# Reordering ScalarE, VectorE and TensorE work around three stage borders of a hybrid decoder layer

## What was changed

1. In the first seven-product step, ScalarE copies the first product's bank out before the sixth operand's upper part and before the splits of the fourth sums (t4), which move behind the second product's; VectorE's last sums of h come after the first six lower parts, and its splits of t4 and the pair sums behind the eighth.
2. In the down products, the additions of three terms stand one pair earlier, between the two lower parts of a pair. The four last late modulation tiles are used two pairs later; their loads are issued at the same pairs as before.
3. In the mixer, the first key rotation's three instructions are spread over columns 3 to 5 instead of standing together at column 2, the query latent is normed at column 7 instead of 4, x is copied out before the second latent's copy, the second latent's total stands within the latent queries, its spread directly behind the first scores, its inverse before the query rotation, and its scaling before the first maxima.

```diff
-LATE_AT = [9, 12, 16, 19]
+LATE_AT = [11, 14, 18, 21]
...
-                if n - 3 in LATE_AT:
+                if n - 1 in LATE_AT:
                     load_lates(1)
...
                     mm.then_inc(ready, 1)
+                    if at_col == 0:
+                        latent_total(1)
...
             scores(0)
-            latent_total(1)
+            spread(LAT_STD_AT + 1)
             absorbed_queries()
             turn_latent(0)
             scores(1)
-            spread(LAT_STD_AT + 1)
             turn_latent(1)
...
                 silu(1, 3)
-                split_sums(2, (gu_ready, 4 + 2))
                 op_hi_part(4)
-                op_hi_part(5)
...
                         copy_result(i, j, (A11, S1, S2, S3).index(m))
+                    if i == PLAIN and p == 0:
+                        op_hi_part(5)
                     op_hi_part(base + p + RING)
+                    if i == PLAIN and p == 1:
+                        split_sums(2, (gu_ready, 4 + 2))
...
                         act.activation(qa_tok[:], ps[:, 1, :], ACT.Copy).then_inc(qa_copied, 1)
+                for j in range(2):
+                    act.wait_ge(x_turned, j + 1)
+                    act.activation(x_tok[:, half(j)], ps[:, 5 + j, :], ACT.Copy).then_inc(x_tok_done, 1)
...
                 empty_latent(1)
-                for j in range(2):
-                    act.wait_ge(x_turned, j + 1)
-                    act.activation(x_tok[:, half(j)], ps[:, 5 + j, :], ACT.Copy).then_inc(x_tok_done, 1)
-
...
                 op_lo_part(3)
-                first_sums(range(SUMS_AT[3] + 1, SUMS_AT[4]))
                 multiply(1, 1, 1, 3)
                 op_lo_part(4)
                 op_lo_part(5)
-                split_sums(2)
-                pair_sums(1)
+                first_sums(range(SUMS_AT[3] + 1, SUMS_AT[4]))
...
                     op_lo_part(base + p + RING)
+                    if i == PLAIN and p == 1:
+                        split_sums(2)
+                        pair_sums(1)
...
-                    if late == 0 and term in (A12, S2, S1):
+                    op_lo_part(down_op(n, 0))
+                    if late == ITERS - 1 and TERMS[t] in (A12, S2, S1):
 
                         for s in range(SETS):
-                            added(term, 0, s)
-                    op_lo_part(down_op(n, 0))
+                            added(TERMS[t], 0, s)
                     op_lo_part(down_op(n, 1))
...
                 def between(c):
-                    if c == 2:
-                        rotate_keys(0)
-                    if c == 4:
-                        normed_query_latent()
+                    if 3 <= c < 6:
+                        rotate_keys(0, c - 3)
                     if c == 6:
                         invert(LAT_STD_AT)
+                    if c == 7:
+                        normed_query_latent()
...
                 latent(0)
-                rotate_keys(1)
+                for part in range(3):
+                    rotate_keys(1, part)
+                invert(LAT_STD_AT + 1)
                 rotate_queries()
-                invert(LAT_STD_AT + 1)
...
                 dve.wait_ge(mixer_landed, 32)
+                latent(1)
                 maxima(0)
-                latent(1)
                 gate_diagonals(1, 0)
```

More of the change, by code:

```diff
@@ L2341, in between, with rotate_keys @@
                 def between(c):
-                    if c == 2:
-                        rotate_keys(0)
-                    if c == 4:
-                        normed_query_latent()
+                    if 3 <= c < 6:
+                        rotate_keys(0, c - 3)
                     if c == 6:
                         invert(LAT_STD_AT)
+                    if c == 7:
+                        normed_query_latent()
                 norm_half(1, 1, between)
-            def rotate_keys(h):
+            def rotate_keys(h, part):
                 bank = ps[:, 4 if h else 5, :]
                 r = slice(0, ROPE)
[L2355 to L2362, removed]
+                if part == 0:
+                    dve.wait_ge(key_tile_ready, 2 * h + 2)
+                    dve.wait_ge(mixer_landed, 32)
+                    if h > 0:
+                        dve.wait_ge(key_rotated, h)
+                    dve.tensor_tensor(rot[r, 0, :], bank[r, :], tab[r, half(h)], ALU.mult)
+                if part == 1:
+                    step(dve.tensor_tensor(rot[r, 1, :], bank[ROPE:P, :], tab[ROPE:P, half(h)], ALU.mult))
+                if part == 2:
+                    dve.tensor_tensor(k_r[r, half(h)], rot[r, 0, :], rot[r, 1, :], ALU.add).then_inc(key_rotated, 1)
             def rotate_queries():
```

## The computation

```python
for l in range(DEPTH):
    mod = c_act @ w_mod[l] + b_mod[l]
    sh1, sc1, g1, sh2, sc2, g2, sh3, sc3, g3 = jnp.split(mod, N_MOD, axis=-1)
    h = modulate(rms_norm(x, norm_ffn1[l]), sh1, sc1)
    x = x + FFN_RES_WEIGHT * g1[:, None, :] * swiglu(h, ffn1_gate[l], ffn1_up[l], ffn1_down[l])
    h = modulate(rms_norm(x, norm_mix[l]), sh2, sc2)
    x = x + g2[:, None, :] * token_mixing(h, w_in[l], q_norm[l], kv_norm[l], w_uq[l], w_ukv[l],
                                          sinks[l], w_o[l], rel_bias)
    h = modulate(rms_norm(x, norm_ffn2[l]), sh3, sc3)
    x = x + FFN_RES_WEIGHT * g3[:, None, :] * swiglu(h, ffn2_gate[l], ffn2_up[l], ffn2_down[l])
return rms_norm(x, norm_final)
```

## Baseline

| | before |
|---|---|
| median of 3 runs | 918.43 us (917.17 to 918.46) |
| profiled execution: time, span of the core shown | 915.75 us, 912.9 us |
| spans of cores 0 to 5, cores 6 and 7 | 910.2 to 913.3 us, 892.4 and 893.2 us |
| mean granted clock, cores 0 to 5, cores 6 and 7 | 0.963 to 0.965, 0.996 |
| TensorE busy | 889.0 us (97%) |
| VectorE, ScalarE, GpSimd busy | 685.7, 416.5, 165.2 us |

### Profiler output for the unedited kernel

How to read it: one execution, slowest core, us unless ns; L and a number is a source line. 1 busy time by engine, 2 the same in 40 slices (tenths; PEclk the granted TensorE clock), 3 DMA queues, 4 the chain that set the end, 5 groups by cost and what they waited for, 6 DMA issues and landing times.

```text
span 912.9 us, 10837 instructions; the slowest of 8 cores (892.4 to 913.3 us)
## 1 busy us (share of the span) xinstructions
PE 889.0 (97%) x3866; PEld 709.2 (78%) x3866; DVE 685.7 (75%) x980; ACT 416.5 (46%) x684; POOL 165.2 (18%) x116
## 2 busy tenths in 40 slices
PE   7999998999999999999999999999999989999996
PEld 2488886888888888888888788878888875668885
DVE  4995958768687786877857567988988377369987
ACT  5551214333434334343343444445656345378784
POOL 0000113333443334433320000001503200000000
PEclk9888887899999999999999999999999999999999
DMA  8956105363655646556378998433332519539991
GB/s 256 335 180 172 48 23 197 115 219 130 228 186 172 219 132 226 182 176 219 131 219 241 277 270 259 127 104 93 95 97 86 183 64 307 212 115 323 341 326 67
DMA packets 51464, 167.69 MB, mean 184 GB/s; under 512 B 5922, under 2 KB 6098, under 8 KB 49492
## 3 DMA queue, kind: packets, MB, share of 16 engines
q1 hardware_dynamic: 47652, 143.67, 50.3%
q0 software_dynamic: 3760, 23.34, 6.8%
HBM read 146.27 MB, written 22.29 MB: 185 GB/s over the span
## 4 chain that ended last, share of the span: by engine, by line
PE 88%; DVE 5%; DMA 3%; ACT 2%; SPq 1%; issue 1%; ACTq 0%; DVEq 0%
PE ps L984 23%; PE ps L985 23%; PE ps L986 23%; PE ps L1439 6%; PE ps L1456 2%; DMA mod_raw<-w_modT_in 2%; PE ps L1370 1%; PE ps L1180 1%; DMA proj_raw<-w_modT_in 1%; PE ps L1059 1%; DVE op_lo L2057 1%; PE ps L1299 1%; PE ps L1302 1%; DVE w_lo L2497 1%; PE ps L1344 1%
## 5 line engine op out<-in xcount | busy, mean ns | idle before, releaser
L984 PE MATMUL ps<-op_lo,op_hi 128*128 128x512 f32 x308 | 120.4, 391 | 2.1 <-DVE op_lo L2057 1.1
L986 PE MATMUL ps<-op_hi 128*128 128x512 f32 x308 | 119.9, 389 | 0.0
L985 PE MATMUL ps<-op_hi,op_lo 128*128 128x512 f32 x308 | 119.8, 389 | 0.0
L984 PE MATMUL ps<-h_lo,op_hi 128*128 128x512 f32 x288 | 113.7, 395 | 0.0
L985 PE MATMUL ps<-h_hi,op_lo 128*128 128x512 f32 x288 | 113.7, 395 | 0.0
L986 PE MATMUL ps<-h_hi,op_hi 128*128 128x512 f32 x288 | 113.6, 395 | 0.0
L1568 ACT ACTIVATE op_hi<-s_sums 128x512 fp32r<-128x512 f32 x72 | 45.3, 630 | 96.4 <-PE ps L986 93.2
L984 PE MATMUL ps<-t_lo,op_hi 128*128 128x512 f32 x216 | 86.0, 398 | 3.1 <-DVE op_lo L2057 3.1
L1568 ACT ACTIVATE op_hi<-d_tiles 128x512 fp32r<-128x512 f32 x69 | 43.6, 632 | 96.9 <-PE ps L986 87.5
L986 PE MATMUL ps<-t_hi,op_hi 128*128 128x512 f32 x216 | 86.0, 398 | 0.0
L985 PE MATMUL ps<-t_hi,op_lo 128*128 128x512 f32 x216 | 86.0, 398 | 0.0
(11 more groups left out here) (287 smaller groups left out, 1863.0 us busy)
## 6 DMA issues: line engine op xcount, KB each, us to landing
w_raw<-wstream_in SPq DMA_DIRECT2D x59, 512.0 KB, 4.7
u_raw<-u_dram SPq DMA_DIRECT2D x77, 256.0 KB, 3.7
raw_h<-wstream_in SPq DMA_DIRECT2D x38, 512.0 KB, 15.5
late_raw<-w_modT_in SPq DMA_DIRECT2D x36, 512.0 KB, 4.3
u_dram<-t_out POOLq DMA_DIRECT2D x11, 1024.0 KB, 6.6
d_tiles<-wdown_in SPq DMA_DIRECT2D x40, 256.0 KB, 6.4
u_dram<-u_out POOLq DMA_DIRECT2D x11, 768.0 KB, 6.9
mod_raw<-w_modT_in SPq DMA_DIRECT2D x16, 512.0 KB, 12.0
```

The source lines that it names most:

```text
L984: pe.matmul(psum, wh, al, start=start, stop=False, **group)
L985: pe.matmul(psum, wl, ah, start=False, stop=False, **group)
L986: return pe.matmul(psum, wh, ah, start=False, stop=stop, **group)
```

## Forecast, written ahead of the run

TensorE was taken to set the pace, busy 889.0 of 912.9 us, so only gaps in front of its matmuls could be won. The terms 4.2+1.3+1.2+2.0 = 8.7 us gave 909.7 us, range 906.5 to 913.5.

## Timing with the edit

Run time went down by 1.1%.

| | before | after |
|---|---|---|
| median of the runs | 918.44 us (6 runs) | 906.46 us (6 runs, 905.62 to 907.07) |
| ratio, 95% interval | | 0.9889 (0.9843 to 0.9934) |
| profiled execution: time, span of the slowest core | 915.75, 913.3 us | 905.62, 903.4 us |
| cores at granted clock 0.963 to 0.965: span | 910.2 to 913.3 us (6) | 903.2, 903.4 us (2) |
| cores at 0.996 or more: span | 892.4, 893.2 us (2) | 880.7 to 882.6 us (6) |

The kernel is faster by 12.0 us by the medians, and by 10.1 us in the profiled pair (the two profiled executions, time against time). In most runs of all kernels a core sits at one of a few mean clocks (about 0.998, 0.965, 0.944), some 22 and 12 us apart in span whatever the kernel, so spans are compared at like clock.

What follows compares the result with a forecast made beforehand.

Steps and rivals of the forecast that it cites:

- The step: First seven-product step: with the copy right behind the first product, 3.1 us of stop and 1.3 of clock go; 4.2 in all.
- A part lost because the stretch at 0.81 ends at a fixed time: First seven-product step: if the slow stretch ends at a fixed time, part of 3.1 and 1.3 us is lost, leaving 4.2.
- The late modulation tiles: Down products: tiles asked for at the same place but used two pairs later end the remaining lower-part wait; 1.3 us.
- The additions to x: Down products: additions start before the term's last pair ends, so the next term finds its bank free; 1.2 us.
- The mixer: Mixer's second half: spread key rotation and earlier x copy; VectorE's first softmax becomes the limit, so of about 3.5 us 2.0 arrive.
- a TensorE without pauses might be throttled longer: Whole kernel: another 60 us at 0.81 would cost 9 to 11 us, giving about 920 us; chance of slower 0.03.

## Review

### Why the prediction was right, and where its terms were off

The forecast was 909.7 us, from 8.7 us of gain in four parts; the kernel took 906.46 us. The way was right, and so was the mechanism in the first seven-product step and the down products; the gain was forecast too small, mostly by one step on the mixer that failed.

The main cause of the gain is that TensorE no longer stops before the third product of the first seven-product step. ScalarE's copy of the first product's bank had stood behind four splits that waited for late sums on VectorE, and the third product adds into that bank. With ScalarE's order alone put into the kernel before, VectorE untouched, the time from the first seven-product matmul to the first down product fell from 354.9 us on the slowest core (353.7 to 355.8 on six) to 351.2 to 351.4 on all eight, and the span of cores at the same mean clock from 912.5 to 908.7 us. With the old order of this step on both engines put back into the changed kernel the span rose by 3.7 us, and by 5.8 us at full clock. That is the largest of four parts which together make 9.2 to 10.3 us at like clock.

Most cores have a stretch, from about 34 us on and over this step, in which TensorE's granted clock is 0.81; they are called slowed here, and the others run at full clock.

- *The step, forecast at 4.2 us: 3.1 for the stop and 1.3 for the clock that falls behind it, less a little.* The slowest core gained 4.0. Both halves of the reasoning were shown. With the stop filled by three matmuls of constants the clock stayed at 0.81 and the steps took 354.1 to 354.4 us, 2.9 more than without a stop. With the stop idle and the rest of the change in, they took 356.0 to 356.1 on three slowed cores and 354.3 on one whose clock did not fall after it. In the kernel before they took 353.7 on the one slowed core whose clock did not fall and 354.7 to 355.8 on the five others. So the stop itself is 2.9, and the clock's fall, to a mean of 0.50 to 0.56 over some 4 us, 1.0 to 2.1 more, by core. The Trainium skill, in "TensorE: Matmul & The Clock Gate", section on the HAM clock gate, says that an idle array is put on 1.2 GHz and comes back only after sustained work; the windows at 0.50 agree (the forecast's 0.55 is a mean over 4 us, with some 3.3 of them at 0.50), but one of six slowed cores in the kernel before kept 0.81 after the same 3.1 us.
- *A part lost because the stretch at 0.81 ends at a fixed time.* The end did not move with the work: from 190 to 195 us the mean clock of the slowest cores was 0.87 before and 0.86 after, though the work was then 4 us further on. (The other slowed cores of the kernel before had 0.86 to 0.92; in all later runs that were traced, with the stop and without it, the stretch ended after 195 us.) Hence the work gained inside the slow stretch is partly paid back behind it, and cores without the stretch gained 5.9 where the slowest one gained 4.0. Their stop was also longer, 4.0 against 3.1 us; the likely reason, not tested, is that ScalarE and VectorE take the same time while TensorE arrives earlier.
- *The late modulation tiles, used two pairs later in the down products, forecast at 1.3 us.* The wait was there on the slowest core and cost 1.7 us (215.1 against 213.4 us for the down products), not 1.3; and the term was too general, as some cores had no such wait. The cores that wait are not always the same, and the metric takes the slowest. That the tiles' place removed it was read from kernels in which other stages differed too; no run moved the tiles alone.
- *The additions to x, one pair earlier in three terms of the down products, forecast at 1.2 us.* Mis-sized; 1.8 us. The number was taken from the list of waits, 0.9 for two stops, with a little refill. There are three borders between terms where additions moved, and the list counts idle time from the drawn end of a matmul, which overlaps the next start by 0.16 us, and leaves out that the first matmul behind a stop is followed 0.30 us later instead of 0.23. Put back alone, the additions cost 1.8 us in the stage on every core.
- *The mixer, with the key rotation spread, the query latent's norm later and the copy of x earlier, forecast at 2.0 us.* This is the step that failed: of about 3.5 us only 2.0 were to arrive, because the first softmax on VectorE would become the limit. It did become the limit, with a wait of 0.8 us that had not been there, but it took the place of a wait of equal length for the latent tile, and the stretch from the latent queries to the first turned probabilities stayed at 16.1 us. All 3.2 us of the projections (45.2 us before, 42.0 after) arrived; with the whole mixer part put back the span rose by 2.8 us. With the key rotation and the query latent's norm alone put back in their old columns the projections took 43.7 us instead of 42.0 and 45.2: the columns gave 1.7, the copy of x with the latent's places 1.5.
- *That a TensorE without pauses might be throttled longer*, the way to 920 us. No run showed it: the stretch at 0.81 ended at the same time before and after. Its price was set somewhat high, at 9 to 11 us for 60 us more: the whole stretch, from about 34 to 193 us, costs 21.5 us (903.3 against 881.8), which makes about 8 us for 60, an estimate. A second stretch near the end did bring later runs of the changed kernels to about 920 us, but it came in the kernel before as well (928 us).
- *The sum, 8.7 us and 909.7 us.* The measured parts on the slowest cores are 4.0 + 3.5 + 3.2 = 10.7, less 0.6 for a later start of the steps and attention, so 10.1 between the two profiled executions. That is 1.4 more than the sum: 1.2 from the mixer, 0.6 from the additions and 0.4 from the tiles, less 0.2 of the step and the 0.6. The medians differ by 12.0, which put the time at 906.46 us, a hair under the lower end of the forecast's 906.5 to 913.5; the range held the measured parts but had no room for what the medians added. About 1 of the remaining 2 us can be read: the slowest of eight cores stood further above the others before. In the kernel before the cores at 0.965 scattered from 909.7 to 914.4 us but for two at 915.0 and 916.8, in the kernel after from 902.4 to 904.2. The tile waits and the clock's fall, which differed from core to core (0 to 1.7 and 0 to 2.1 us), are gone. The rest, that runs of the kernel before beside the kernel after mostly took 917.2 to 918.6 us while its profiled one took 915.75, stays open: their cores were not recorded one by one.

### What to carry to other kernels

When an accumulating product must wait for its bank to be copied out, look at what stands before the copy in the copying engine's program: here one reordering of ScalarE, with no work saved, gave the largest part, 4.0 of 10.1 us. Price a stop of TensorE by the distance between the starts of matmuls, not by the idle time in the list of waits, and add what the clock loses behind it. And before a gain is written off because another engine becomes the limit, look for the wait that the new one replaces.

### What the runs showed of the hardware

- The stretch at clock 0.81 is not given to a whole die (cores 0 to 3, 4 to 7). In the profiled run of the kernel after, cores 6 and 7 had it and the six others did not; in that of the kernel with the old order of the step put back, cores 2, 3, 6 and 7. The spans at 0.965 and at 0.998 are 903.3 and 881.8 us in the kernel after. The Trainium skill, "TensorE: Matmul & The Clock Gate", in its note on the peak-current limiter, has 13/16 of the clock for the whole die once three of its cores run dense matmuls, and held as long as the load lasts. The level agrees with 0.81; its reach and its end do not: it ended between 192 and 194 us in the kernels before and after, and between 195 and 198 us in the later ones, with TensorE busy all the time. The slowest core of the kernel after, last windows with it:

```profile
185.00:190.00 5.00, 5.00 (x21) 4.15 (x20) 2.04 (x2) 2.23 (x4) 2.07 (x2) 0.81 0.90 376
190.00:195.00 5.00, 5.00 (x21) 4.13 (x20) 2.76 (x5) 1.12 (x2) 3.49 (x2) 0.86 0.64 160
195.00:200.00 5.00, 5.00 (x23) 4.13 (x22) 3.82 (x7) 2.31 (x5) 0.00 (x0) 1.00 0.93 234
```

- Cores with a mean clock of 0.944 had a second slow stretch near the end. In the kernel with the filled stop (core 4):

```profile
500.00:700.00 200.00, 197.37 (x874) 162.17 (x873) 160.90 (x247) 98.45 (x168) 20.28 (x10) 1.00 0.55 160
...
800.00:900.00 100.00, 98.72 (x410) 79.77 (x409) 80.55 (x82) 72.85 (x88) 0.00 (x0) 0.85 0.79 258
```

It costs some 12 us, more than the whole change gives (the kernel before has 912.5 us at 0.965 and 924.8 at 0.944), and it is why the medians of the changed kernels lie near 920 us in the later runs and not near 907.
- The same idle stop of 3.1 us lowered TensorE's clock on some cores and not on others of one run: the first down product came 353.7 us after the first seven-product matmul on one slowed core of the kernel before, and 355.8 us on another.
